# Expert weights dealt to partitions by neighbouring rows: 4 KB runs, down units of full rows, strided transposes

## The chip, the cores and the metric

The kernel runs on one core of a Trainium2 chip. The metric is the time of one execution on the device in microseconds (us), the median over several runs. The profile is that of one execution; its times are counted from the start of its span.

## What is computed

The kernel is one layer of a hybrid encoder for 512 prompt rows and 8 x 16 sample rows, 640 rows in all with 1024 channels, in float32. An input projection is followed by stick-breaking attention and a gated short convolution; both are merged and added to x. Then come the experts, which this change touches, and a gate on a per-layer input. Of the reference:

```python
def hier_moe(h, w_rg, b_rg, w_re, b_re, w_eg, w_eu, w_ed):
    ...
    gate = p_sel[..., None] * jnp.sum(jax.nn.one_hot(eidx, N_EXPERTS, dtype=jnp.float32) * w2[..., None], axis=-2)
    gate = gate.astype(h.dtype)
    out = jnp.zeros_like(h)
    for e in range(N_EXPERTS):
        y = (jax.nn.silu(h @ w_eg[e]) * (h @ w_eu[e])) @ w_ed[e]
        out = out + gate[..., e:e + 1] * y
    return out
```

There are 16 experts. The gate and up matrices are 1024 x 512, the down matrix is 512 x 1024. Each row goes to two experts of one group.

## The kernel before

**Products.** Each float32 product is made of three matmuls on rounded parts: high times high, low times high, high times low (`three`, lines 451 to 453). In the expert stage the rows of an expert (`xh`, `xl`, then `mh`, `ml`), turned so that the contraction lies on the partitions, are the stationary operand; the weights (`whi`, `wlo`), 512 columns wide, are the moving one. In the profile's names the moving operand stands first.

**Units.** Weights travel in units of 512 KB: `raw`, 128 partitions x 2 blocks x 512 columns. SyncE's queue loads a unit (`load_unit`, line 380), ScalarE makes its high part (`split_hi`, line 399, recorded at line 403), VectorE its low part (`split_lo`, line 405, recorded at line 407), TensorE uses it. In the expert stage there are 12 raw buffers and a ring of 4 slots for the parts. A unit may be split when TensorE is done with the unit four before it, and a raw buffer is loaded anew when the low part of the unit 12 before it is made. An expert has 12 units: 4 for gate, 4 for up, 4 for down. A gate or up unit holds contraction rows k and k + 1 of the blocks of 128 rows: partition p holds rows 128k + p and 128(k + 1) + p, each a run of 2 KB. A down unit holds two blocks of 128 rows and one half (512) of the 1024 output columns.

**Order.** 128 rows for each expert have been scattered to `moe_rows` by then. The order of the loop over experts is written out for each engine:

- TensorE (`expert`): gate of expert e, `hidden_rows(e - 1)` (line 2067: four transposes of `hm`, recorded at line 2071), up of e, `expert_rows(e + 1)` (line 2041: eight transposes of `xe`, line 2047), `down(e - 1)` (line 2074: both units of output half 0 into bank 2, then both of half 1 into bank 3).
- ScalarE (`expert_scalar`): high parts of up's units, `mh`, the silu, high parts of down's units, `xh`, high parts of the next gate's units 12 and 13, the copy of y's half 0 (`out_rows`, line 1061, recorded at line 1064), high parts of 14 and 15, the copy of half 1.
- VectorE (`expert_vector`): low parts in the same order, with `ml` after up's, the product `hm` after the third of down's and `xl` after the fourth.
- SyncE's queue (`expert_loads`): the next expert's rows, then the units in the order of use. GpSimd's queue stores y to `moe_out`.

Expert 0 has its own start: its rows are gathered on TensorE by products with `oh` (line 2030), and the rows of expert 1 are read from `moe_rows` once the scatter is done. After the last expert the outputs are gathered by GpSimd and added, and the last stage (norm, `w_ple_gate`, result) follows. An overflow path, for experts with more than 128 rows, stands behind `If(over > 0)`; the trace has no instruction of it.

Of the kernel before, what the change touches and what calls it, by code (L numbers as in the profile page):

```python
# [110 lines left out]
def program(nc, I, O):  # L111
    ctx = ExitStack()
    with ctx:
# [360 lines left out]
        def _(sp):  # L474
# [88 lines left out]

            gup = [I[n].rearrange("o e (k p) f -> p (o e) k f", p=P) for n in ("w_exp_gate", "w_exp_up")]
            dwn = I["w_exp_down"].rearrange("o e (k p) f -> p (o e) k f", p=P)

            def gate_up_src(e, j):
                return gup[j // 4][:, bass.ds(e, 1), 2 * (j % 4):2 * (j % 4) + 2].rearrange("p o k f -> p (o k) f")

            def down_src(e, j):  # L570
                return dwn[:, bass.ds(e, 1), 2 * (j % 2):2 * (j % 2) + 2,
                           (j // 2) * W:(j // 2 + 1) * W].rearrange("p o k f -> p (o k) f")

            sp.wait_ge(s_hn, 2 * NT)
            sp.dma_start(lnb[:, :], I["ln_ple"].to_broadcast([P, D])).then_inc(s_ln, 16)
            for j in range(4):
                load_unit(sp, Unit(U_M + j), gate_up_src(0, j))
            sp.wait_ge(s_rt, 1)
            for j in range(4, 8):
                load_unit(sp, Unit(U_M + j), gate_up_src(0, j))  # L580
            sp.wait_ge(s_sq, 2 * NT)
            for j in range(4):
                if j == 2:
                    sp.wait_ge(s_mm, 5 * (U_P + 2))
                load_unit(sp, Unit(U_M + 8 + j), gate_up_src(1, j))
            sp.wait_ge(s_scat, 16 * 2 * NT)
            sp.dma_start(xe[:, 1], Xd[C:2 * C, :]).then_inc(s_xe[1], 16)

            def expert_loads(e, par, rows_next=True):

                if rows_next:
                    sp.wait_ge(s_xt, 2 * e)
                    sp.dma_start(xe[:, 1 - par], Xd[bass.ds((e + 1) * C, C), :]).then_inc(s_xe[1 - par], 16)
                for j in range(4, 8):
                    load_unit(sp, Unit(U_M - 4 + j, NSTREAM, e), gate_up_src(e, j))
                for j in range(4):
                    load_unit(sp, Unit(U_M + 4 + j, NSTREAM, e), down_src(e - 1, j))
                if rows_next:
                    for j in range(4):
                        load_unit(sp, Unit(U_M + 8 + j, NSTREAM, e), gate_up_src(e + 1, j))  # L600

# [4 lines left out]
            for j in range(4):  # L606
                load_unit(sp, Unit(U_G - 4 + j), down_src(NE - 1, j))

            sp.wait_ge(s_flag, 1)
            over = sp.value_load(flag[0:1, 0:1], min_val=0, max_val=1)  # L610
            with sp.If(over > 0):
                sp.wait_ge(s_scatv, 16 * 2 * NT)
                with sp.Fori(0, NE) as e:
                    with sp.Fori(0, OV_TILES) as o:
                        n = e * OV_TILES + o
                        sp.wait_ge(s_o_act, 3 * n + 3)
                        sp.dma_start(xe[:, 0], Xd[bass.ds(NE * C + n * P, P), :]).then_inc(s_o_x, 16)
                        for j in range(12):
                            if j >= RING:
                                sp.wait_ge(s_o_pe, 14 * n + j - 2)  # L620
                            sp.dma_start(raw[:, j % RING], gate_up_src(e, j) if j < 8 else down_src(e, j - 8)
                                         ).then_inc(s_o_raw[j % RING], 16)
                sp.wait_ge(s_o_act, 3 * NE * OV_TILES + 3)
# [189 lines left out]
        def _(act):  # L813
# [247 lines left out]
            def out_rows(n, e, par, turn, unit):  # L1061
                act.wait_ge(s_mm, unit.mm())
                act.wait_ge(s_yo[par], 16 * turn)
                sc.activation(y[:, par, n * W:(n + 1) * W], bank[2 + n][:, :], ACT.Copy).then_inc(s_y, 1)
# [12 lines left out]
            def expert_scalar(e, par, turn, rows_next=True):  # L1077
# [10 lines left out]
                split_hi(act, u(13))  # L1088
                out_rows(0, e - 1, 1 - par, turn, u(9))
                split_hi(act, u(14))  # L1090
# [9 lines left out]
            hidden_hi(NE - 1)  # L1100
            out_rows(0, NE - 1, 1, NE // 2 - 1, Unit(U_G - 3))
            out_rows(1, NE - 1, 1, NE // 2 - 1, Unit(U_G - 1))
# [3 lines left out]
            with act.If(over > 0):  # L1106
# [4 lines left out]
                with act.Fori(0, NE * OV_TILES) as o:  # L1111
                    act.wait_ge(s_o_pe, 14 * o + 5)
                    sc.activation(si[:, :], bank[0][:, :], ACT.Silu).then_inc(s_o_act, 1)
                    act.wait_ge(s_o_free, o + 1)
                    for n in range(2):
                        act.wait_ge(s_o_pe, 14 * o + 12 + 2 * n)
                        sc.activation(y[:, 0, n * W:(n + 1) * W], bank[2 + n][:, :], ACT.Copy).then_inc(s_o_act, 1)
# [577 lines left out]
        def _(pe):  # L1695
# [371 lines left out]
            def hidden_rows(e):  # L2067
                pe.wait_ge(s_hm, e + 1)
                pe.wait_ge(s_htl, e)
                for q in range(4):  # L2070
                    ins = pe.transpose(bank[6][:, q * P:(q + 1) * P], hm[:, q * P:(q + 1) * P], ident[:, :])
                ins.then_inc(s_ht, 1)

            def down(u, e):
                pe.wait_ge(s_htl, e + 1)
                for n in range(2):
                    pe.wait_ge(s_y, 2 * e)
                    for i in range(2):
                        product(u.plus(2 * n + i), bank[2 + n][:, :], mh, ml, 2 * i, i == 0, i == 1)

# [26 lines left out]
            with pe.If(over > 0):  # L2107
                with pe.Fori(0, NE * OV_TILES) as o:
# [3 lines left out]
                    for k in range(KD):  # L2112
                        ins = pe.transpose(bank[4 + k // 4][:, (k % 4) * P:(k % 4 + 1) * P], xe[:, 0, k * P:(k + 1) * P],
                                           ident[:, :])
                    ins.then_inc(s_o_pe, 1)
                    pe.wait_ge(s_o_dve, 3 * o + 4)
                    for j in range(12):
                        if j == 8:
                            pe.wait_ge(s_o_dve, 3 * o + 5)
                            for q in range(4):  # L2120
                                ins = pe.transpose(bank[6][:, q * P:(q + 1) * P], hm[:, q * P:(q + 1) * P], ident[:, :])
# [3 lines left out]
                        a, k0, nk = (oxT, 2 * (j % 4), KD) if j < 8 else (omT, 2 * (j % 2), FE // P)  # L2125
                        out = bank[j // 4] if j < 8 else bank[2 + (j - 8) // 2]
                        for kk in range(2):
                            ins = pe.matmul(out[:, :], a[:, k0 + kk], raw[:, j % RING, kk], start=k0 + kk == 0,
                                            stop=k0 + kk == nk - 1)
                        ins.then_inc(s_o_pe, 1)  # L2130
# [35 lines left out]
```

## Time and profile before

| | |
|---|---|
| median of 3 runs | 955.45 us (953.34 to 955.79) |
| span of the profiled execution, first to last instruction | 953.1 us |
| PE busy | 879.9 us (92 %) |
| VectorE (DVE) busy | 590.8 us (62 %) |
| ScalarE (ACT) busy | 449.5 us (47 %) |
| all transfers | 201.10 MB, mean 211 GB/s |

The profile gives no time of its own for the profiled execution beside its span. PE's end times are modelled and matmuls overlap in the record, so PE is judged here by the distance from one start to the next and not by its busy time. "DMA share" is the mean busy share of the core's 16 transfer engines; it can pass 1, as packets overlap. "PEclk" is the granted clock of TensorE, 1.00 being full speed.

### The profile page before, as it was taken

Reading aid. Unit: us, or ns where it says so; the run is one execution under the profiler, and the core shown is the slowest. Engines: PE = TensorE matmul, PEld = TensorE weight load, DVE = VectorE, ACT = ScalarE, POOL = GpSimd, SP = SyncE. Lnnn points to the kernel's source line nnn. Section 1 sums busy time; section 2 is a strip of 40 time slices with the busy share of each in tenths; the row PEclk is TensorE's granted clock in tenths of the full one; section 3 lists DMA queues with packets and bytes.
Section 4 is the critical chain, followed back from the end, with each engine's and each line's share of the span. In section 5 each row is a group of like instructions: output and inputs, shape, how many; then the busy total and the mean of one; then the engine's idle time right before and its main releaser. Section 6 shows DMA issues by size and latency. Waiting matters only on the chain.

```text
span 953.1 us, 14708 instructions
## 1 busy us (share of the span) xinstructions
PE 879.9 (92%) x5287; PEld 758.1 (80%) x5287; DVE 590.8 (62%) x757; ACT 449.5 (47%) x652; POOL 110.3 (12%) x169
## 2 busy tenths in 40 slices
PE   5999999899899999999999989999999999982898
PEld 3878888788799998999878877888777777761786
DVE  5476356865434353233434676999888988984752
ACT  5412444333333333222421456888788878873431
POOL 3435620000000000000000040000000000004300
PEclk9999999999999999999999998999999999996799
DMA  8024793120455664533200779999999999996311
GB/s 312 1 89 132 221 293 110 34 78 12 129 163 177 193 183 133 199 97 107 88 23 1 243 288 376 391 394 392 391 394 391 392 392 393 391 389 247 101 45 56
DMA packets 121651, 201.10 MB, mean 211 GB/s; under 512 B 6670, under 2 KB 44206, under 8 KB 121600
## 3 DMA queue, kind: packets, MB, share of 16 engines
q1 hardware_dynamic: 112960, 170.32, 51.3%
q0 software_dynamic: 8640, 30.09, 9.3%
q8 instruction: 34, 0.56, 0.2%
q14 instruction: 17, 0.14, 0.0%
HBM read 173.08 MB, written 27.30 MB: 210 GB/s over the span
## 4 chain that ended last, share of the span: by engine, by line
PE 59%; DMA 12%; SPq 9%; DVE 8%; issue 6%; POOL 3%; ACT 3%; DVEq 0%; POOLq 0%; ACTq 0%
PE bank L451 17%; PE bank L453 16%; PE bank L452 16%; DMA raw<-in_w_exp_down 9%; SPq L383 8%; DVE wlo L407 2%; PE bank L1701 2%; ACT whi L403 2%; PE bank L1868 1%; PE bank L1815 1%; PE bank L1910 1%; DVE qn L1159 1%; DMA moe_rows<-h,slotm 1%; POOL moe_rows L753 1%; PE bank L1884 1%
## 5 line engine op out<-in xcount | busy, mean ns | idle before, releaser
L407 DVE TENSOR_TENSOR wlo<-raw,whi 128x1024 fp32r<-128x1024 f32 (+1 forms) x266 | 313.2, 1194 | 129.1 <-ACT whi L403 119.2
L403 ACT ACTIVATE whi<-raw 128x1024 fp32r<-128x1024 f32 (+1 forms) x266 | 273.4, 1035 | 170.5 <-PE bank L453 120.6
L451 PE MATMUL bank<-hh,whi 128*128 128x320 f32 x448 | 142.8, 319 | 0.0
L452 PE MATMUL bank<-hh,wlo 128*128 128x320 f32 x448 | 138.9, 310 | 0.0
L453 PE MATMUL bank<-hl,whi 128*128 128x320 f32 x448 | 138.8, 310 | 0.0
L451 PE MATMUL bank<-whi,hh 128*128 128x512 f32 x280 | 113.5, 405 | 8.8 <-DVE hl L1159 6.5
L453 PE MATMUL bank<-wlo,hh 128*128 128x512 f32 x280 | 110.7, 395 | 0.0
L451 PE MATMUL bank<-whi,xh 128*128 128x512 f32 x256 | 103.3, 404 | 7.9 <-DVE wlo L407 6.4
L452 PE MATMUL bank<-whi,hl 128*128 128x512 f32 x280 | 110.4, 394 | 0.0
L453 PE MATMUL bank<-wlo,xh 128*128 128x512 f32 x256 | 100.7, 393 | 0.0
L452 PE MATMUL bank<-whi,xl 128*128 128x512 f32 x256 | 100.5, 393 | 0.0
L451 PEld LDWEIGHTS bank<-hh,whi 128*128 128x128 f32 x448 | 84.8, 189 | 0.3 <-issue 0.3
L452 PEld LDWEIGHTS bank<-hh,wlo 128*128 128x128 f32 x448 | 84.8, 189 | 0.0
L453 PEld LDWEIGHTS bank<-hl,whi 128*128 128x128 f32 x448 | 84.4, 188 | 0.0
L451 PEld LDWEIGHTS bank<-whi,hh 128*128 128x128 f32 x280 | 53.5, 191 | 20.5 <-DVE hl L1159 7.7
L451 PEld LDWEIGHTS bank<-whi,xh 128*128 128x128 f32 x256 | 48.5, 190 | 21.8 <-DVE wlo L407 9.5
L453 PEld LDWEIGHTS bank<-wlo,hh 128*128 128x128 f32 x280 | 53.3, 190 | 11.5
L452 PEld LDWEIGHTS bank<-whi,hl 128*128 128x128 f32 x280 | 53.6, 191 | 10.2
L966 ACT ACTIVATE sg<-bank 128x320 f32<-128x320 f32 x32 | 14.0, 437 | 98.2 <-PE bank L453 98.2
L453 PEld LDWEIGHTS bank<-wlo,xh 128*128 128x128 f32 x256 | 48.5, 190 | 10.5
L452 PEld LDWEIGHTS bank<-whi,xl 128*128 128x128 f32 x256 | 48.7, 190 | 9.4
L451 PE MATMUL bank<-whi,mh 128*128 128x512 f32 x128 | 52.1, 407 | 3.0 <-DVE ml L1159 3.0
(251 smaller groups left out, 1295.5 us busy)
## 6 DMA issues: line engine op xcount, KB each, us to landing
raw<-in_w_exp_gate SPq DMA_DIRECT2D x64, 512.0 KB, 12.0
raw<-in_w_exp_up SPq DMA_DIRECT2D x64, 512.0 KB, 11.8
raw<-in_w_exp_down SPq DMA_DIRECT2D x64, 512.0 KB, 12.5
raw<-in_w_in SPq DMA_DIRECT2D x40, 512.0 KB, 6.3
moe_rows<-zero POOLq DMA_DIRECT2D x16, 512.0 KB, 13.1
kc<-in_cache_k SPq DMA_DIRECT2D x16, 512.0 KB, 5.1
vc<-in_cache_v SPq DMA_DIRECT2D x8, 1024.0 KB, 5.2
moe_out<-y POOLq DMA_DIRECT2D x16, 512.0 KB, 6.6
```

The source lines that it names most:

```text
L383: sp.dma_start(raws[u.raw], src).then_inc(s_raw[u.raw], 16)
L403: nc.scalar.activation(part(whi[:, u.slot], short), part(raws[u.raw], short), ACT.Copy).then_inc(s_hi, 1)
L407: nc.vector.tensor_tensor(out=part(wlo[:, u.slot], short), in0=part(raws[u.raw], short), in1=part(whi[:, u.slot], short).bitcast(F32), op= ...
L451: pe.matmul(out, a_hi, b_hi, start=first, stop=False, skip_group_check=True)
L452: pe.matmul(out, a_lo, b_hi, start=False, stop=False, skip_group_check=True)
L453: return pe.matmul(out, a_hi, b_lo, start=False, stop=last, skip_group_check=True)
L753: pool.indirect_dma_start(out=Xd[:, :], out_offset=bass.IndirectOffsetOnAxis(ap=slots[:, k, t:t + 1], axis=0), in_=h2[:, t, :], in_offset= ...
L966: sc.activation(sg[:, half_rows(h)], bank[5 + h][:, 0:HALF], ACT.Sigmoid).then_inc(s_gate, 1)
L1159: return ve.tensor_tensor(out=out, in0=a, in1=b, op=op)
L1701: ins = pe.transpose(out, src, idn)
L1815: pe.matmul(step_bank(n, r)[:, 0:keys_of(n)], qT[rows, p, i * P:(i + 1) * P], kT[rows, p, 0:keys_of(n)], start=True, stop=False, skip_grou ...
L1868: ins = pe.transpose(bank[kb][:, hp * P:(hp + 1) * P], kc[:, 2 * i + kb, hp * P:(hp + 1) * P], ident[:, :])
```

## The change

The contraction rows of the experts are dealt to the partitions by neighbours: in gate and up partition p holds rows 8p to 8p + 7, in down rows 4p to 4p + 3. A gate or up unit is then two neighbouring rows of a partition, one run of 4 KB. A down unit is one full row of 1024 columns per partition, also 4 KB, and carries both halves of the outputs. So TensorE runs both output halves in each down unit, into banks 2 and 3 in turn, and the copies of y wait for the last down unit (half 0 for its first three matmuls, half 1 for all six). The rows of an expert are transposed with every 8th column (every 4th for `hm`), and the products with `oh` take every 8th column of `h2`. Waits, numbers of instructions and bytes stay as they were otherwise. The core of the diff:

```diff
-            gup = [I[n].rearrange("o e (k p) f -> p (o e) k f", p=P) for n in ("w_exp_gate", "w_exp_up")]
-            dwn = I["w_exp_down"].rearrange("o e (k p) f -> p (o e) k f", p=P)
+            gup = [I[n].rearrange("o e (p q) f -> p (o e) (q f)", p=P) for n in ("w_exp_gate", "w_exp_up")]
+            dwn = I["w_exp_down"].rearrange("o e (p q) f -> p (o e) (q f)", p=P)
 
             def gate_up_src(e, j):
-                return gup[j // 4][:, bass.ds(e, 1), 2 * (j % 4):2 * (j % 4) + 2].rearrange("p o k f -> p (o k) f")
+                return gup[j // 4][:, bass.ds(e, 1), 2 * W * (j % 4):2 * W * (j % 4 + 1)].rearrange("p o c -> p (o c)")
 
             def down_src(e, j):
-                return dwn[:, bass.ds(e, 1), 2 * (j % 2):2 * (j % 2) + 2,
-                           (j // 2) * W:(j // 2 + 1) * W].rearrange("p o k f -> p (o k) f")
+                return dwn[:, bass.ds(e, 1), D * j:D * (j + 1)].rearrange("p o c -> p (o c)")
+
+            def load_rows(u, src):
+                sp.wait_ge(s_lo, u.split_before())
+                sp.dma_start(raws[u.raw].rearrange("p a c -> p (a c)"), src).then_inc(s_raw[u.raw], 16)
...
             def out_rows(n, e, par, turn, unit):
-                act.wait_ge(s_mm, unit.mm())
+                act.wait_ge(s_mm, unit.half(n))
...
-                out_rows(0, e - 1, 1 - par, turn, u(9))
+                out_rows(0, e - 1, 1 - par, turn, u(11))
...
                 for k in range(KD):
-                    ins = pe.matmul(bank[4 + k // 4][:, (k % 4) * P:(k % 4 + 1) * P], h2[:, t, k * P:(k + 1) * P],
+                    ins = pe.matmul(bank[4 + k // 4][:, (k % 4) * P:(k % 4 + 1) * P], h2[:, t, k::KD],
...
-                        ins = pe.transpose(bank[4 + half][:, q * P:(q + 1) * P],
-                                           xe[:, par, (4 * half + q) * P:(4 * half + q + 1) * P], ident[:, :])
+                        ins = pe.transpose(bank[4 + half][:, q * P:(q + 1) * P], xe[:, par, 4 * half + q::KD], ident[:, :])
...
-                    ins = pe.transpose(bank[6][:, q * P:(q + 1) * P], hm[:, q * P:(q + 1) * P], ident[:, :])
+                    ins = pe.transpose(bank[6][:, q * P:(q + 1) * P], hm[:, q::FE // P], ident[:, :])
...
             def down(u, e):
                 pe.wait_ge(s_htl, e + 1)
-                for n in range(2):
-                    pe.wait_ge(s_y, 2 * e)
-                    for i in range(2):
-                        product(u.plus(2 * n + i), bank[2 + n][:, :], mh, ml, 2 * i, i == 0, i == 1)
+                pe.wait_ge(s_y, 2 * e)
+                for i in range(4):
+                    pe.wait_ge(s_lo, u.plus(i).count())
+                    for n in range(2):
+                        three(pe, bank[2 + n][:, :], mh[:, i], ml[:, i], whi[:, u.plus(i).slot, n], wlo[:, u.plus(i).slot, n],
+                              i == 0, i == 3).then_inc(s_mm, 2 + n)
```

All expert loads go by `load_rows` in place of `load_unit`; its wait is the same. The overflow path is changed likewise.

## Rows read from the trace of the kernel before

**Rows 1.** The page, part 2: GB/s moved in 40 equal slices

```profile
GB/s 312 1 89 132 221 293 110 34 78 12 129 163 177 193 183 133 199 97 107 88 23 1 243 288 376 391 394 392 391 394 391 392 392 393 391 389 247 101 45 56
```

**Rows 2.** Timeline, TensorE, line 2071: start us, us, instruction

```profile
583.09 0.60 PE L2071 MATMUL bank<-ident,hm 128*128 128x128 f32 x4
...
653.95 0.60 PE L2071 MATMUL bank<-ident,hm 128*128 128x128 f32 x4
...
840.93 0.60 PE L2071 MATMUL bank<-ident,hm 128*128 128x128 f32 x4
...
852.30 0.60 PE L2071 MATMUL bank<-ident,hm 128*128 128x128 f32 x4
```

**Rows 3.** Windows: busy us of each engine (instructions), PEclk, DMA share, GB/s

```profile
583.09:653.95 70.86, 70.86 (x337) 58.99 (x336) 66.36 (x64) 60.41 (x72) 2.25 (x4) 1.00 1.05 391
653.95:840.93 186.98, 180.57 (x841) 146.18 (x840) 167.10 (x162) 153.81 (x181) 5.32 (x10) 1.00 1.05 392
```

**Rows 4.** Waits, 560 to 840 us: who waited for whom, us, times, longest

```profile
ACT whi L403 <- DMA raw<-in_w_exp_up: 19.4, 40, 1.1
ACT whi L403 <- DMA raw<-in_w_exp_down: 15.3, 43, 0.8
...
PE bank L451 <- DVE wlo L407: 6.4, 10, 0.8
```

**Rows 5.** Timeline, TensorE, 600 to 640 us

```profile
601.94 0.39 PE L451 MATMUL bank<-whi,xh 128*128 128x512 f32 x1
...
606.48 0.39 PE L453 MATMUL bank<-wlo,xh 128*128 128x512 f32 x1
606.71 1.03 PE L2047 MATMUL bank<-ident,xe 128*128 128x128 f32 x8
607.50 0.48 PE L451 MATMUL bank<-whi,mh 128*128 128x512 f32 x1
607.82 0.40 PE L452 MATMUL bank<-whi,ml 128*128 128x512 f32 x1
```

**Rows 6.** Transfers, 12 to 17 us, then 700 to 710 us

```profile
DMA packets 717, 2.06 MB, mean 413 GB/s; under 512 B 64, under 2 KB 64, under 8 KB 717
...
DMA packets 1888, 3.90 MB, mean 390 GB/s; under 512 B 114, under 2 KB 114, under 8 KB 1888
```

**Rows 7.** Timeline, TensorE, w_out stage

```profile
469.67 0.39 PE L451 MATMUL bank<-whi,hh 128*128 128x512 f32 x1
...
475.79 0.39 PE L451 MATMUL bank<-whi,hh 128*128 128x512 f32 x1
```

**Rows 8.** Groups by form, 600 to 860 us, VectorE then ScalarE: busy, mean ns, idle before

```profile
L407 DVE TENSOR_TENSOR wlo<-raw,whi 128x1024 fp32r<-128x1024 f32 x167 | 201.0, 1223 | 24.8 <-ACT whi L403 16.4
L1159 DVE TENSOR_TENSOR xl<-bank,xh 128x512 fp32r<-128x512 f32 x26 | 16.7, 683 | 0.0
...
L403 ACT ACTIVATE whi<-raw 128x1024 fp32r<-128x1024 f32 x166 | 175.1, 1062 | 43.9 <-DMA raw<-in_w_exp_up 19.4 <-DMA raw<-in_w_exp_down 17.3 <-PE bank L453 6.5
L1064 ACT ACTIVATE y<-bank 128x512 f32<-128x512 f32 x28 | 16.4, 584 | 0.0
```

**Rows 9.** Timeline, the stage's end, VectorE, TensorE, ScalarE; in brackets the idle time before

```profile
852.76 2.51 DVE L407 TENSOR_TENSOR wlo<-raw,whi 128x1024 fp32r<-128x1024 f32 x2 [0.20 <-ACT whi L403]
...
855.93 0.79 PE L451 MATMUL bank<-whi,mh 128*128 128x512 f32 x1 [3.03 <-DVE ml L1159]
...
863.24 0.60 ACT L1064 ACTIVATE y<-bank 128x512 f32<-128x512 f32 x1 [2.13 <-PE bank L453]
```

**Rows 10.** Line 2047: first start; weight load, ns min/median/max

```profile
572.51 1.97 PE L2047 MATMUL bank<-ident,xe 128*128 128x128 f32 x8 [4.88 <-DMA xe<-moe_rows]
...
L2047 PEld LDWEIGHTS bank<-ident,xe x120: 137/140/231, 572.5 to 828.7; 128*128 128x128 f32 x120
```

**Rows 11.** Groups by form, VectorE, 530 to 560 us: busy, mean ns

```profile
L1159 DVE TENSOR_TENSOR beats<-beats,earlier 128x80 f32<-128x80 f32 x2 | 0.5, 242 | 0.1
...
L1159 DVE TENSOR_TENSOR prod<-lg,og 128x80 f32<-128x80 f32 x1 | 0.3, 295 | 0.0
```

More of the change, by code:

```diff
@@ L576, in _ @@
             for j in range(4):
-                load_unit(sp, Unit(U_M + j), gate_up_src(0, j))
+                load_rows(Unit(U_M + j), gate_up_src(0, j))
             sp.wait_ge(s_rt, 1)
             for j in range(4, 8):
-                load_unit(sp, Unit(U_M + j), gate_up_src(0, j))
+                load_rows(Unit(U_M + j), gate_up_src(0, j))
             sp.wait_ge(s_sq, 2 * NT)
@@ L584, in _ @@
                     sp.wait_ge(s_mm, 5 * (U_P + 2))
-                load_unit(sp, Unit(U_M + 8 + j), gate_up_src(1, j))
+                load_rows(Unit(U_M + 8 + j), gate_up_src(1, j))
             sp.wait_ge(s_scat, 16 * 2 * NT)
@@ L594, in expert_loads @@
                 for j in range(4, 8):
-                    load_unit(sp, Unit(U_M - 4 + j, NSTREAM, e), gate_up_src(e, j))
+                    load_rows(Unit(U_M - 4 + j, NSTREAM, e), gate_up_src(e, j))
                 for j in range(4):
-                    load_unit(sp, Unit(U_M + 4 + j, NSTREAM, e), down_src(e - 1, j))
+                    load_rows(Unit(U_M + 4 + j, NSTREAM, e), down_src(e - 1, j))
                 if rows_next:
                     for j in range(4):
-                        load_unit(sp, Unit(U_M + 8 + j, NSTREAM, e), gate_up_src(e + 1, j))
+                        load_rows(Unit(U_M + 8 + j, NSTREAM, e), gate_up_src(e + 1, j))
             with sp.Fori(0, NE // 2 - 1) as i:
@@ L606, in _ @@
             for j in range(4):
-                load_unit(sp, Unit(U_G - 4 + j), down_src(NE - 1, j))
+                load_rows(Unit(U_G - 4 + j), down_src(NE - 1, j))
             sp.wait_ge(s_flag, 1)
@@ L620, in _ @@
                                 sp.wait_ge(s_o_pe, 14 * n + j - 2)
-                            sp.dma_start(raw[:, j % RING], gate_up_src(e, j) if j < 8 else down_src(e, j - 8)
-                                         ).then_inc(s_o_raw[j % RING], 16)
+                            sp.dma_start(raw[:, j % RING].rearrange("p a c -> p (a c)"),
+                                         gate_up_src(e, j) if j < 8 else down_src(e, j - 8)).then_inc(s_o_raw[j % RING], 16)
                 sp.wait_ge(s_o_act, 3 * NE * OV_TILES + 3)
@@ L1100, in _ @@
             hidden_hi(NE - 1)
-            out_rows(0, NE - 1, 1, NE // 2 - 1, Unit(U_G - 3))
+            out_rows(0, NE - 1, 1, NE // 2 - 1, Unit(U_G - 1))
             out_rows(1, NE - 1, 1, NE // 2 - 1, Unit(U_G - 1))
@@ L1114, in _ @@
                     act.wait_ge(s_o_free, o + 1)
+                    act.wait_ge(s_o_pe, 14 * o + 14)
                     for n in range(2):
-                        act.wait_ge(s_o_pe, 14 * o + 12 + 2 * n)
                         sc.activation(y[:, 0, n * W:(n + 1) * W], bank[2 + n][:, :], ACT.Copy).then_inc(s_o_act, 1)
@@ L2112, in _ @@
                     for k in range(KD):
-                        ins = pe.transpose(bank[4 + k // 4][:, (k % 4) * P:(k % 4 + 1) * P], xe[:, 0, k * P:(k + 1) * P],
+                        ins = pe.transpose(bank[4 + k // 4][:, (k % 4) * P:(k % 4 + 1) * P], xe[:, 0, k::KD],
                                            ident[:, :])
@@ L2120, in _ @@
                             for q in range(4):
-                                ins = pe.transpose(bank[6][:, q * P:(q + 1) * P], hm[:, q * P:(q + 1) * P], ident[:, :])
+                                ins = pe.transpose(bank[6][:, q * P:(q + 1) * P], hm[:, q::FE // P], ident[:, :])
                             ins.then_inc(s_o_pe, 1)
@@ L2124, in _ @@
                         pe.wait_ge(s_o_raw[j % RING], 48 * o + 16 * (j // RING) + 16)
-                        a, k0, nk = (oxT, 2 * (j % 4), KD) if j < 8 else (omT, 2 * (j % 2), FE // P)
-                        out = bank[j // 4] if j < 8 else bank[2 + (j - 8) // 2]
                         for kk in range(2):
-                            ins = pe.matmul(out[:, :], a[:, k0 + kk], raw[:, j % RING, kk], start=k0 + kk == 0,
-                                            stop=k0 + kk == nk - 1)
+                            if j < 8:
+                                k = 2 * (j % 4) + kk
+                                ins = pe.matmul(bank[j // 4][:, :], oxT[:, k], raw[:, j % RING, kk], start=k == 0,
+                                                stop=k == KD - 1)
+                            else:
+                                ins = pe.matmul(bank[2 + kk][:, :], omT[:, j - 8], raw[:, j % RING, kk], start=j == 8,
+                                                stop=j == 11, skip_group_check=True)
                         ins.then_inc(s_o_pe, 1)
```

## Prediction

> **What bounds the kernel now.** I read the slices of the page first: the rate row [rows 1] stands at 389 to 394 GB/s from the 26th slice on, for eleven slices on end, and this plateau is the expert stage, about 575 to 863 us of the span. The reader is to see a row that is flat, not high: transfers are at a ceiling. Next I split the stage by what TensorE does. The four transposes of `hidden_rows` (line 2071) come once per expert, so their starts are a clock of the loop [rows 2]. From 583.09 to 653.95 four experts pass, 17.72 us each; from there to 840.93 ten pass, 18.70 us each. The windows table for the two stretches [rows 3] shows the transfers equally full in both (391 and 392 GB/s, share 1.05), while PE is 70.86 of 70.86 us busy in the first and 180.57 of 186.98 in the second. So the first four experts live on weights loaded ahead, and then the transfers set the pace: 14 transfers of 512 KB per expert (12 weight units, the rows in, the outputs out) are 7.34 MB, and 7.34 MB in 18.70 us is 392.5 GB/s, the plateau.
>
> The waits in the stage [rows 4] agree: ScalarE's splits wait for weight transfers, PE waits for VectorE's low parts, which wait for those splits.
>
> PE has its own floor. Matmul follows matmul at 0.227 us (20 intervals between the first two rows of [rows 5]). The eight transposes run from 606.71 to 607.50 and the first interval after them is 0.32, which is 0.09 more than 0.227: 0.88 us, 0.11 each. An expert is 72 matmuls and 12 transposes: 72 x 0.227 + 12 x 0.11 = 17.7 us. That is the 17.72 of the fast stretch. So what faster transfers can give is 10 x (18.70 - 17.72) = **9.8 us**, and no more from this stage.
>
> **Weight transfers.** The same bytes go in half as many packets: 128 runs of 4 KB for 256 of 2 KB. What does a packet cost beside its bytes? Two stretches with full transfer engines tell [rows 6]: from 700 to 710 us, 3.90 MB in 1888 packets, mean 390 GB/s; from 12 to 17 us, when rows of x (4 KB) and w_in units (2 KB) share the queue, 2.06 MB in 717 packets, mean 413 GB/s. Bigger packets, higher rate. Some 6 % of the packets are the 4-byte ones of the semaphores. The rest come to 2.2 KB and about 3.15 KB each. All at 4 KB should do at least as well as 413, and drawn on by the same slope it would be some 425; the row at 3.15 KB is the nearer, and I take 413 to 420. An expert's bytes then take 17.5 to 17.8 us, at PE's own 17.72. A deficit of 0.05 per expert is 0.7 us over 14 experts, and the weights loaded ahead, which carried four experts at a deficit of 0.98 each (3.9 us), cover it. PE becomes the bound, and I credit all 9.8 us. The other bound is no credit at all (the rate stays at 392).
>
> The Trainium skill, "DMA: Bandwidth & Descriptors", section "Why small descriptors are slow (HBM only)", gives a fixed overhead of about 3 cycles a packet over 32-byte beats. By an estimate from that page 67 cycles for 2 KB and 131 for 4 KB are only 2.3 % apart, 401 GB/s, less than the rows show at 3.15 KB.
>
> The runs of one unit now lie 16 KB apart in memory instead of side by side. No row loads so; it can only lower the rate, and it belongs to the first rival.
>
> **Down units.** The number of matmuls and weight loads is the same (24 per expert). The output bank changes every third matmul instead of every twelfth. In the w_out stage it changes every sixth, and there 27 intervals from 469.67 to 475.79 are 0.227 us each [rows 7]: nothing. But both output banks now close in the last down unit, so ScalarE's first copy of y waits for all of it but three matmuls, and `split_hi` of units 14 and 15 are queued behind that copy. By hand, from the end of the issue of the first down unit, with 6 x 0.227 = 1.36 us a unit, 0.2 us from the next start to the release of a reader, and durations of [rows 8] (high part 1.06, low part 1.22, copy 0.58, other VectorE steps 0.68): the copy ran from 2.6 to 3.2; it now starts at 3.6 and ends at 4.2. Unit 14's high part then ends at 5.3 and its low part at 6.5; PE wants it at 6.8. Unit 15 is ready at 7.7 for 8.2. The cover is 0.3 to 0.5 us, where it was 1.5. VectorE is the tighter engine. Its work for one expert is 12 x 1.22 + 4 x 0.68 = 17.4 us of 17.72, and it now idles some 1.4 us before unit 14's low part, then runs behind its old schedule; followed around the loop it delivers the next expert's unit 12 about 0.1 to 0.3 us before PE wants it. So the wait is just covered. I charge 0.07 us per expert, **1.0 us**; ends: 0, and 0.7 us each (10 us), which is the part of the 1.4 us that no slack absorbs if VectorE keeps to 1.22 and all hand-offs are 0.1 longer.
>
> **The tail.** After the last transposes (852.30) PE waits until 855.93 [rows 2, 9]: ml comes behind the low parts of two late units (852.76, two for 2.51 us). In the new order the same hand schedule gives 4.3 us between the two instead of 3.6, as both high parts wait for the copy: **+0.7 us**. The two last copies of y follow the end of the products; the second starts when it did (863.24) [rows 9], for the first has 0.68 us of matmuls to hide in: 0. What follows (store, gather, the gate product) hangs on this end and moves with it, one for one.
>
> **Strided transposes.** Each of 120 + 64 transposes now loads its weights (the data, stationary) with 32 or 16 bytes between elements, and so do the 40 products with `oh` (80 records), which are under cover: PE stands 4.88 us waiting for the first gathered rows [rows 10] after them. The load takes 140 ns on record [rows 10]; 0.11 us from one transpose to the next is 0.86 ns for each of 128 elements. No row of PE steps over elements. The nearest row is VectorE's `prod`, 80 elements read 16 bytes apart: 295 ns against 242 for a dense tensor of 80 [rows 11], 53 ns or 0.7 ns an element, though its other operand is a repeated view too. Bounds: 0 to twice the time, 0 to 0.11 us each. The row's surcharge on 128 elements would be 0.085 us, near the upper end. I take 0 all the same, for a reason of pace: the moving side of PE reads an element every 0.44 ns (0.227 us for 512 columns), the load one in 0.86, so half of its fetches can be lost before the load feels it, while VectorE's row has a pattern of four dimensions that may be what it pays for. A gain is excluded, as the same 128 elements are read.
>
> **Sum.** -9.8 + 1.0 + 0.7 = -8.1 us, and perhaps 0.3 us off the first weight unit, which I leave out. The profiled span is 953.1 us; the median of the runs is 955.45, 2.35 above it, and I keep that: 945.0 + 2.35 = 947.3, said as **947**.
>
> **Rivals.** (A) *The transfers do not speed up*: the ceiling is bytes, or the 16 KB steps cost what the packets give. For: 392 is flat whatever mix runs. Against: 413 in [rows 6]. Then only +1.0 and +0.7 stand: about 957. Chance 0.10.
>
> (B) *Half the packet gain*: at 401 GB/s an expert's bytes take 18.3 us. The excess over PE is 14 x 0.6 - 3.9 of cover = 4.6 us instead of 9.8; with +0.7 and little of the 1.0, 955.45 - 5.2 + 1 = 951. Against it: 413. The figure of 401 is what the page above gives. Chance 0.08.
>
> (C) *Strided loads cost, and it ends slower.* Place: `expert_rows` and `hidden_rows`, 176 transposes on PE's own path once PE is the bound. At twice the time, 176 x 0.11 = 19.4 us, and 80 loads with `oh` overrun their 4.9 us of cover by up to 3.9: 947.3 + 19.4 + 3.9 - 1.0 (the order then has slack) = about 969. It decides from 8.1 / 176 = 46 ns per transpose, some 40 % more. For it: the extra 53 ns of [rows 11]. Against: the load's slower pace. The Trainium skill, "Advanced Engine Details and Errata", section "SBUF Cachelines", says reads run in full only when the next access falls in the same 16-byte line, and here none does; the rule speaks for (C), and no row here tests it on PE. Chance 0.20.
>
> (D) *VectorE becomes the bound*, at 0.7 us per expert: 947.3 + 9 = 956. Chance 0.07, the rest 0.02 slower.
>
> **How the numbers follow.** The forecast has 0.53. A difference of 0.3 % (2.9 us) is about what a measurement of this kernel tells from none. Below 952.6: forecast and (B), and a part of (C) and (D) that costs little, 0.65. Within: (A), most of (D), strides at 30 to 60 % of a load, 0.17. Above 958.3: 0.18. The range runs from 943.5 (no charge for order or tail, and a little off the start) to 960, which leaves out the dear end of (C).
>
> **What would show it.** The starts of line 2071 should be 17.7 to 17.8 us apart throughout; the rate row should fall below the ceiling's share late in the stage, with the transfers no longer full, and where they are full they should show 413 or more; ScalarE's waits should move from weight transfers to PE, at the first copy of y, with the two copies 1 to 3 us closer together; the interval of line 2047's transposes should stay 0.11 us. If their loads show 200 ns or more, (C) holds; periods of 18.7 with full transfers are (A); periods of 18.4 with idle transfers and a full VectorE are (D).

## The result, and the profile after

| | before | after |
|---|---|---|
| median of the runs, us | 955.62 (953.34 to 956.00, 4 runs) | 951.42 (949.89 to 951.68, 4 runs) |
| profiled execution's span, us | 953.1 | 950.0 |

The ratio is 0.996 (95 % interval 0.995 to 0.997): faster by 0.4 %, 4.2 us by the medians. Forecast were 8.4 us (955.45 to 947). The sign was right and the time lies in the range, but half of the gain is missing. What follows finds where it went: the expert loop gained nearly what was predicted, and most of that was paid back once, ahead of the loop.

The page of the changed kernel, its GB/s in 40 slices and the chain that ended last. They answer to [rows 1].

```profile
GB/s 313 1 89 127 224 293 115 34 78 12 133 160 179 193 186 130 199 97 109 89 23 1 210 280 394 341 409 409 413 411 412 412 411 412 412 334 205 116 45 56
...
PE 89%; DVE 5%; issue 2%; ACT 2%; POOL 1%; DMA 1%; POOLq 0%; DVEq 0%; ACTq 0%
```

The plateau is now 409 to 413 GB/s. Transfers hold 1 % of the chain (12 % before, and 9 % more of SyncE's queue) and TensorE 89 % (59 % before): the bound has changed hands.

The clock of the loop, the starts of the hidden rows' transposes (line 2073, it was 2071), from the timeline of TensorE; they answer to [rows 2].

```profile
590.99 0.63 PE L2073 MATMUL bank<-ident,hm 128*128 128x128 f32 x4
591.38 0.48 PE L451 MATMUL bank<-whi,xh 128*128 128x512 f32 x1
...
608.76 0.63 PE L2073 MATMUL bank<-ident,hm 128*128 128x128 f32 x4
...
839.82 0.63 PE L2073 MATMUL bank<-ident,hm 128*128 128x128 f32 x4
...
851.21 0.63 PE L2073 MATMUL bank<-ident,hm 128*128 128x128 f32 x4
```

From 590.99 to 839.82 14 experts pass in 248.83 us, 17.77 us each, with no slow part behind a fast one. Before it was 257.84 us. But the first of them comes 7.90 us later than before (583.09).

Windows of the stage (busy us of each engine with its instructions, PEclk, DMA share, GB/s), to set beside [rows 3].

```profile
700.00:750.00 50.00, 50.00 (x237) 41.90 (x236) 45.80 (x46) 42.17 (x51) 1.60 (x3) 1.00 1.03 412
800.00:840.00 40.00, 40.00 (x190) 33.51 (x189) 37.22 (x36) 34.42 (x41) 1.60 (x3) 1.00 1.02 410
```

PE is busy for the whole of both, where from 653.95 to 840.93 it was busy for 180.57 of 186.98 us before. The rate of 412 GB/s is what PE now asks for: 7.34 MB per expert in 17.77 us is 413. Is it also the transfers' ceiling? The time from a load's issue to its landing tells. These are the loads of up's units in two windows of the changed kernel, 626.54 to 662.09 and 768.72 to 804.27, with the number of loads and the median time to landing in us:

```profile
raw<-in_w_exp_up SPq DMA_DIRECT2D x9, 512.0 KB, 9.2
...
raw<-in_w_exp_up SPq DMA_DIRECT2D x8, 512.0 KB, 9.6
```

A queue that was faster than PE would empty, and this time would shrink. It grows instead, by 0.4 us in eight experts. So the transfers fall behind by 0.05 us per expert, need some 17.82 us for its 7.34 MB, and 412 GB/s is their ceiling too. The loads that run ahead carry the difference.

The waits from 560 to 840 us, beside [rows 4].

```profile
ACT whi L403 <- PE bank L453: 32.2, 90, 5.7
...
ACT xh L1052 <- PE bank L2033: 17.7, 2, 16.4
ACT y L1067 <- PE bank L453: 14.1, 14, 1.1
...
PE bank L451 <- issue: 4.2, 1, 4.2
```

ScalarE's splits wait for PE to free their slots and no longer for transfers, and the first copy of y waits for the last down unit, 1.0 us each time. The row of `xh` is new in size: ScalarE stands 16.4 us for the products with `oh` (line 2033). That is the lead to follow. The timeline of the changed kernel around it, first TensorE, then the weight loads of the line:

```profile
544.39 19.09 PE L2033 MATMUL bank<-oh,h 128*128 128x128 f32 x80
...
577.26 1.05 PE L2050 MATMUL bank<-ident,xe 128*128 128x128 f32 x8
582.55 0.76 PE L451 MATMUL bank<-whi,xh 128*128 128x512 f32 x1 [4.24 <-issue]
...
L2033 PEld LDWEIGHTS bank<-oh,h x80: 316/335/336, 544.2 to 562.9; 128*128 128x128 f32 x80
```

and the kernel before at the same place:

```profile
544.60 9.09 PE L2030 MATMUL bank<-oh,h 128*128 128x128 f32 x80
...
L2030 PEld LDWEIGHTS bank<-oh,h x80: 188/192/193, 544.4 to 553.3; 128*128 128x128 f32 x80
```

The 80 records take 19.09 us for 9.09: 10.0 us more, 0.125 us each; the recorded load went from 192 to 335 ns. The prediction put these products under 4.88 us of cover [rows 10]. The cover was really 3.17 us: the end of the products is 9.79 us later (563.48 for 553.69), but expert 1's first product starts at 582.55 for 575.93, 6.62 later. Why not 4.88 us, VectorE's timeline of the changed kernel shows (in brackets its idle time):

```profile
576.02 3.50 DVE L407 TENSOR_TENSOR wlo<-raw,whi 128x1024 fp32r<-128x1024 f32 x3 [1.63 <-ACT whi L403]
579.44 0.68 DVE L1162 TENSOR_TENSOR hm<-bank,si 128x512 f32<-128x512 f32 x1
580.04 1.21 DVE L407 TENSOR_TENSOR wlo<-raw,whi 128x1024 fp32r<-128x1024 f32 x1
581.17 1.28 DVE L1162 TENSOR_TENSOR xl<-bank,xh 128x512 fp32r<-128x512 f32 x2
```

Three low parts, then `hm` (which needs expert 0's last product, started at 577.03), one more low part and the two halves of `xl`: that chain ends at 582.45, and expert 1 can't start before. In the kernel before the same chain had to wait for the gathered rows itself; VectorE's timeline there, after its last low part (570.25, 1.22 us long):

```profile
574.29 0.69 DVE L1159 TENSOR_TENSOR xl<-bank,xh 128x512 fp32r<-128x512 f32 x1 [2.82 <-ACT xh L1049]
```

It had 2.82 us to spare, and 0.16 us more between the two halves. The gathered rows stopped being late after 3.2 us, and this chain was next. The profile files the wait that remains, 4.24 us, under "issue", so it names no releaser; that VectorE's chain is what ends it is read from the two times, 582.45 and 582.55.

To close the account of the profiled spans (each number is a difference of rows like those above):

| stretch | us |
|---|---|
| expert 1's first product | +6.62 |
| from there to the first hidden transposes: 14 matmuls at half the clock (0.43 apart for 0.227) where it was 7 | +1.28 |
| 14 periods (257.84 to 248.83) | -9.01 |
| last gate and up products (11.37 to 11.39) | +0.02 |
| tail wait (852.30 to 855.93, now 851.21 to 855.31) | +0.47 |
| last down products to the end of y (7.91 to 7.83) | -0.08 |
| the rest of the kernel (89.26 to 86.86) | -2.40 |
| sum | -3.10 |

The last stage before the end is not touched by the change. The same stretch is 86.9 to 89.5 us in the eight experiments below (87.3 and 89.5 in the two that keep the old order of the down units), so I put the 2.40 down to the single execution and not to the change. Its slowest gathers are what differs (three of ten at 1.93 to 2.02 us before, two of ten at 1.39 and 1.41 after, the others 0.94 to 1.00); why, no run was made for. The 1.28 is no price of the change either: behind the same wait of 4.24 us experiment 5 had 6 matmuls at half the clock and was faster there than the kernel before. Without these two the change is worth 2.0 us by its profile, against 4.2 us by the medians. That last difference is not explained. The size of the gain is not known to better than some 2 us: ten runs of experiment 5, which differs from the change in the order of two copies alone, lie between 947.74 and 956.03 us. The profile decides only on where the large terms lie.

### The profile page after: what moved, and what is told of

Same layout as the page of the kernel before. It is cut to its first block, busy times and chain, and to the rows that moved or that the text cites. A ratio compares the mean times of both kernels' runs of the same rounds, so it can differ in the third digit from the quotient of the medians.

```text
span 950.0 us, 14702 instructions
## 1 busy us (share of the span) xinstructions
PE 887.1 (93%) x5287; PEld 772.9 (81%) x5287; DVE 586.7 (62%) x757; ACT 446.7 (47%) x652; POOL 108.1 (11%) x169
## 4 chain that ended last, share of the span: by engine, by line
PE 89%; DVE 5%; issue 2%; ACT 2%; POOL 1%; DMA 1%; POOLq 0%; DVEq 0%; ACTq 0%
PE bank L451 25%; PE bank L453 25%; PE bank L452 25%; PE bank L1704 2%; PE bank L2033 2%; PE bank L1871 1%; PE bank L2050 1%; PE bank L1818 1%; PE bank L1913 1%; PE bank L1983 1%; PE bank L1887 1%; ACT whi L403 1%; DVE wlo L407 1%; PE bank L2073 1%; PE bank L1831 1%
## 5 line engine op out<-in xcount | busy, mean ns | idle before, releaser
L407 DVE TENSOR_TENSOR wlo<-raw,whi 128x1024 fp32r<-128x1024 f32 (+1 forms) x266 | 309.0, 1189 | 125.5 <-ACT whi L403 121.1
L403 ACT ACTIVATE whi<-raw 128x1024 fp32r<-128x1024 f32 (+1 forms) x266 | 269.6, 1033 | 151.6 <-PE bank L453 139.8
```

Of the source, the lines that this page charges most:

```text
L403: nc.scalar.activation(part(whi[:, u.slot], short), part(raws[u.raw], short), ACT.Copy).then_inc(s_hi, 1)
L407: nc.vector.tensor_tensor(out=part(wlo[:, u.slot], short), in0=part(raws[u.raw], short), in1=part(whi[:, u.slot], short).bitcast(F32), op= ...
```

## Experiments

Experiments 1 and 2 change the loads of expert 0 together with its `oh` products; 7 and 8 change the products alone. Experiments 1 to 4 ran beside the kernel before with a median of 954.40 us (19 runs), 5 to 8 beside it at 955.68 us (13 runs).

**1. The strided `oh` products undone.** Expert 0's gate and up go back to the old layout, and with them the `oh` products to dense columns; the other 15 experts stay as changed.

```diff
+            gup0 = [I[n].rearrange("o e (k p) f -> p (o e) k f", p=P) for n in ("w_exp_gate", "w_exp_up")]
+            def first_src(j):
+                return gup0[j // 4][:, 0:1, 2 * (j % 4):2 * (j % 4) + 2].rearrange("p o k f -> p (o k) f")
...
-                load_rows(Unit(U_M + j), gate_up_src(0, j))
+                load_unit(sp, Unit(U_M + j), first_src(j))
...
-                    ins = pe.matmul(bank[4 + k // 4][:, (k % 4) * P:(k % 4 + 1) * P], h2[:, t, k::KD],
+                    ins = pe.matmul(bank[4 + k // 4][:, (k % 4) * P:(k % 4 + 1) * P], h2[:, t, k * P:(k + 1) * P],
```

> The kernel after, but expert 0's gate and up units are loaded as before (blocks of 128 rows, 2 KB runs), and the 40 products with oh read dense columns again. It computes the whole reference. Theory (the strided weight loads of the oh products delay the stage's start by 6.6 us and cost 1.3 us more at the half clock): the 80 records take about 9.1 us instead of 19.1, the first line-2073 transposes start at 583 us instead of 591, the periods stay 17.78 us, and the time falls by 7 to 8 us below the kernel after, to about 943.5. Rival (the start is late for another reason, such as transfers or the queue's order): the oh products get short, but the first transposes stay near 590 and the time within 2 us of the kernel after.

Measured: 944.35 us (941.48 to 946.01), ratio 0.990 (0.986 to 0.993), against 951.42 for the change as given. The profile's span is 939.8. TensorE's timeline and the loads of the line in this experiment:

```profile
544.51 9.09 PE L2038 MATMUL bank<-oh,h 128*128 128x128 f32 x80
...
571.59 1.97 PE L2055 MATMUL bank<-ident,xe 128*128 128x128 f32 x8 [4.05 <-DMA xe<-moe_rows]
...
582.18 0.63 PE L2078 MATMUL bank<-ident,hm 128*128 128x128 f32 x4
...
L2038 PEld LDWEIGHTS bank<-oh,h x80: 187/192/192, 544.3 to 553.2; 128*128 128x128 f32 x80
```

The loads are back at 192 ns, the wait for the gathered rows is back (4.05), and the first hidden transposes start 8.81 us sooner than in the changed kernel. The loop's periods are unchanged, 17.77 us. So the loss ahead of the loop belongs to expert 0's start, and this version, 7.1 us below the change as given, beats both kernels. That the products are the cause and not the loads of expert 0, experiment 7 shows.

**2. The same edit alone, on the kernel before.** Only expert 0's gate and up in the new layout, and strided `oh` products.

```diff
+                sp.dma_start(raws[u.raw].rearrange("p a c -> p (a c)"),
+                             gup0[j // 4][:, 0:1, 2 * W * (j % 4):2 * W * (j % 4 + 1)].rearrange("p o c -> p (o c)")
...
-                    ins = pe.matmul(bank[4 + k // 4][:, (k % 4) * P:(k % 4 + 1) * P], h2[:, t, k * P:(k + 1) * P],
+                    ins = pe.matmul(bank[4 + k // 4][:, (k % 4) * P:(k % 4 + 1) * P], h2[:, t, k::KD],
```

> The kernel before, but expert 0's gate and up units alone are dealt by neighbours (4 KB runs), and the oh products read every 8th column. It computes the whole reference. Theory: the oh products take 19.1 us instead of 9.1, the stage starts 6 to 8 us later, and the time rises by as much, to about 962. If the later start only lets more weights arrive ahead (the loads go on meanwhile), the transfer-bound stage gives some of it back: up to 4 us, 958. Rival (strided loads are not the cause): 955 to 956.

Measured: 957.12 us (953.92 to 960.59), ratio 1.003 (1.001 to 1.005), slower by 2.7 us. TensorE's timeline of this experiment:

```profile
542.76 19.09 PE L2039 MATMUL bank<-oh,h 128*128 128x128 f32 x80
...
588.06 0.60 PE L2080 MATMUL bank<-ident,hm 128*128 128x128 f32 x4
...
841.99 0.60 PE L2080 MATMUL bank<-ident,hm 128*128 128x128 f32 x4
```

19.09 us again, with the other experts old. The expectation named 962 us, or down to 958 if the loop gave some back; it gave back. The loop now takes 253.93 us for 257.84. While PE came late, the transfers ran on, so the fast part lasts longer (eight periods at 17.73 us before the 18.7 set in, where it was four). In a stage bound by transfers a late PE gets 3.9 us back; once PE is the bound, as in the changed kernel, it gets nothing back. That is why the same 10 us cost 7.1 us there and 2.7 here.

**3. The 4 KB runs alone.** The kernel before with all expert loads in the new layout, dense transposes, the old down order.

```diff
-            gup = [I[n].rearrange("o e (k p) f -> p (o e) k f", p=P) for n in ("w_exp_gate", "w_exp_up")]
-            dwn = I["w_exp_down"].rearrange("o e (k p) f -> p (o e) k f", p=P)
+            gup = [I[n].rearrange("o e (p q) f -> p (o e) (q f)", p=P) for n in ("w_exp_gate", "w_exp_up")]
+            dwn = I["w_exp_down"].rearrange("o e (p q) f -> p (o e) (q f)", p=P)
```

> The kernel before with the new weight transfers alone: 4 KB runs; products, order of the down units, copies of y and dense transposes as before. Its weights lie in other places than the products assume, so its outputs are not the reference's; the work is the same in kind and amount. Theory (two 4 KB packets cost less than four of 2 KB, PE is the bound then): plateau at 411 to 412 GB/s, periods 17.7 us, 9 to 10 us below the kernel before, 945 to 946.5. Rival (the rate rose for another reason in the kernel after, such as its order): plateau 392, time 955.

Measured: 942.82 us (941.17 to 943.49), ratio 0.987 (0.983 to 0.991): 11.6 us. TensorE's timeline, then a window and the packets from 700 to 710 us, of this experiment:

```profile
581.25 0.60 PE L2074 MATMUL bank<-ident,hm 128*128 128x128 f32 x4
...
811.72 0.60 PE L2074 MATMUL bank<-ident,hm 128*128 128x128 f32 x4
...
700.00:750.00 50.00, 50.00 (x240) 41.55 (x239) 47.29 (x45) 43.18 (x51) 1.59 (x3) 1.00 1.03 412
DMA packets 1137, 4.13 MB, mean 413 GB/s; under 512 B 128, under 2 KB 128, under 8 KB 1137
```

13 periods of 17.73 us. The period of the changed kernel is 0.045 us longer. That is all that its 12 strided transposes and its new down order cost together in an expert, and 14 x 0.045 = 0.6 us in the stage. The credit of 9.8 us is there in full; the medians show 1.8 us more than it.

**4. Half the run, the rest of the change kept.** The same partition layout and distances in memory, but every unit in runs of 2 KB.

```diff
-            gup = [I[n].rearrange("o e (p q) f -> p (o e) (q f)", p=P) for n in ("w_exp_gate", "w_exp_up")]
+            gup = [I[n].rearrange("o e (p q) f -> p (o e) q f", p=P) for n in ("w_exp_gate", "w_exp_up")]
...
-                return gup[j // 4][:, bass.ds(e, 1), 2 * W * (j % 4):2 * W * (j % 4 + 1)].rearrange("p o c -> p (o c)")
+                return gup[j // 4][:, bass.ds(e, 1), j % 4::4].rearrange("p o q f -> p (o q) f")
```

> The kernel after, but each unit is loaded in 2 KB runs (two rows of a partition that are 4 apart, or half rows), so packets are 2 KB again while the steps between partitions stay 16 KB and 8 KB. The weights are not where the products assume, so its outputs are not the reference's. Theory (the packet's size sets the rate): plateau 392 GB/s, periods of 18.7 us once the weights loaded ahead are used up, and a time of about 951.4 + 9 less some us of the later start, 957 to 961. Rival (the layout in memory, not the packet, gives the rate): plateau 412, time 951 to 952.

Measured: 957.82 us (956.04 to 961.67), ratio 1.004 (1.002 to 1.006). Late in the stage, TensorE's timeline, a window and the packets from 800 to 810 us, of this experiment:

```profile
807.69 0.63 PE L2074 MATMUL bank<-ident,hm 128*128 128x128 f32 x4
...
826.39 0.63 PE L2074 MATMUL bank<-ident,hm 128*128 128x128 f32 x4
...
800.00:840.00 40.00, 38.06 (x177) 30.84 (x176) 35.84 (x36) 33.15 (x40) 1.06 (x2) 1.00 1.05 392
DMA packets 1817, 3.93 MB, mean 393 GB/s; under 512 B 109, under 2 KB 109, under 8 KB 1817
```

With 2 KB runs the old ceiling is back, 392 GB/s and periods of 18.7 us. The size of the packets sets the rate, not how far apart the units' runs lie. From the two rates, for one of 16 transfer engines: 2,048 B at 392 / 16 GB/s is 83.6 ns and 4,096 B at 412 / 16 is 159 ns. 75.5 ns for the second 2 KB leaves 8 ns that a packet costs beside its bytes. This takes all packets for 2 KB, while the mean before was 2.2 KB. The packets' own times in the trace agree: the median took 85 ns at 2,048 B in the kernel before, 160 ns at 4,096 B in the changed one and 9 ns at 4 B in both.

The Trainium skill, "DMA: Bandwidth & Descriptors", section "Why small descriptors are slow (HBM only)", gives about 3 cycles of overhead a packet; the estimate from it was 401 GB/s. The measurement decides: 412, and some 8 ns a packet.

**5. The first copy of y behind the splits of units 14 and 15**, in the changed kernel.

```diff
-                out_rows(0, e - 1, 1 - par, turn, u(11))
                 split_hi(act, u(14))
                 split_hi(act, u(15))
+                out_rows(0, e - 1, 1 - par, turn, u(11))
                 out_rows(1, e - 1, 1 - par, turn, u(11))
```

> The kernel after, but ScalarE makes the high parts of units 14 and 15 before both copies of y. It computes the whole reference. Theory (the copy costs only the tail, as the wait is covered inside the loop): periods unchanged at 17.78 us, the wait between the last line-2073 transposes and the next product falls from 4.1 us to 3.1 to 3.5, the time by 0.5 to 1 us, 950.5 to 951. Rival (the queue behind the copy costs PE something per expert): periods fall by 0.04 us or more towards 17.73.

Measured: 953.11 us (947.74 to 956.03), ratio 0.997 (0.996 to 0.999), not told apart from the change as given (0.996, 0.995 to 0.997); the expected 0.5 to 1 us less did not show in the time. TensorE's timeline of this experiment:

```profile
582.18 0.76 PE L451 MATMUL bank<-whi,xh 128*128 128x512 f32 x1 [4.24 <-issue]
...
589.07 0.63 PE L2073 MATMUL bank<-ident,hm 128*128 128x128 f32 x4
...
837.90 0.63 PE L2073 MATMUL bank<-ident,hm 128*128 128x128 f32 x4
...
849.29 0.63 PE L2073 MATMUL bank<-ident,hm 128*128 128x128 f32 x4
...
852.84 0.50 PE L451 MATMUL bank<-whi,mh 128*128 128x512 f32 x1 [2.92 <-DVE ml L1162]
```

248.83 us for 14 periods, to the last digit as before the edit: within the loop the copy in front of the splits costs nothing. At the tail the wait is 3.55 us (849.29 to 852.84) instead of 4.10: here the order does cost its 0.55. Expert 1's first products, from 582.18 to 589.07, take 6.89 us for 8.44 in the changed kernel and 7.16 in the kernel before, at the same wait of 4.24 us as in the changed kernel: how long the half clock lasts there is the execution's.

**6. Experiments 1 and 5 together.**

> Expert 0's gate and up in the old layout with dense oh products, and both copies of y behind the splits. It computes the whole reference. Expected: the gain of the first (7 to 8 us) and of the second (0.5 to 1) add up: about 943.5, the best of all.

Measured: 945.14 us (942.20 to 946.48), ratio 0.989 (0.986 to 0.991), the same as experiment 1 alone, where 943.5 was expected. The 0.55 us of tail don't show in the time. TensorE's timeline and a window after the tail wait show where they went in this execution:

```profile
847.18 0.80 PE L451 MATMUL bank<-whi,mh 128*128 128x512 f32 x1 [2.92 <-DVE ml L1167]
...
846.00:850.00 4.00, 2.82 (x7) 2.24 (x8) 0.89 (x2) 0.40 (x1) 0.53 (x1) 0.56 0.87 277
```

The wait is as short as in experiment 5, but the granted clock behind it is 0.56, and 14 matmuls come 0.43 us apart. After the wait of 2.92 in experiment 5 none did. What the clock does after such a wait varies from one execution to the next by more than the wait was cut.

**7 and 8. How the price depends on the stride.** The changed kernel with the columns of the `oh` products at a step of 2 elements (8 bytes), then 4 (16 bytes), for 8 (32 bytes) in the change and 1 in the kernel before. One run each.

```diff
-                    ins = pe.matmul(bank[4 + k // 4][:, (k % 4) * P:(k % 4 + 1) * P], h2[:, t, k::KD],
+                    ins = pe.matmul(bank[4 + k // 4][:, (k % 4) * P:(k % 4 + 1) * P], h2[:, t, (k // 2) * 256 + k % 2:(k // 2) * 256 + 256:2],
```

```diff
-                    ins = pe.matmul(bank[4 + k // 4][:, (k % 4) * P:(k % 4 + 1) * P], h2[:, t, k::KD],
+                    ins = pe.matmul(bank[4 + k // 4][:, (k % 4) * P:(k % 4 + 1) * P], h2[:, t, (k // 4) * 512 + k % 4:(k // 4) * 512 + 512:4],
```

> The kernel after, but the oh products read columns with a step of 2 elements (8 bytes) instead of 8 (32 bytes). The rows of expert 0 then have their channels in another order than the weights, so the outputs are not the reference's. Theory (a load slows when the next element is not in the same 16 bytes): with two elements to each 16 bytes the load is as fast as dense, 9.1 us for the 80 records. Rival (any step costs the same): 19.1 us. A cost by distance would lie between.

> As the run before, with a step of 4 elements (16 bytes), one element to each 16 bytes. The outputs are not the reference's. Theory: 19.1 us as with a step of 8. Rival (cost grows with distance): between 9.1 and 19.1, some 14 us.

Measured: 943.38 us with step 2, 950.95 us with step 4. The weight loads of the line and its timeline, step 2:

```profile
L2033 PEld LDWEIGHTS bank<-oh,h x80: 193/196/197, 542.4 to 551.8; 128*128 128x128 f32 x80
...
542.66 9.57 PE L2033 MATMUL bank<-oh,h 128*128 128x128 f32 x80
...
569.99 1.17 PE L2050 MATMUL bank<-ident,xe 128*128 128x128 f32 x8 [3.82 <-DMA xe<-moe_rows]
...
580.81 0.63 PE L2073 MATMUL bank<-ident,hm 128*128 128x128 f32 x4
```

and step 4:

```profile
L2033 PEld LDWEIGHTS bank<-oh,h x80: 309/329/332, 542.6 to 561.0; 128*128 128x128 f32 x80
...
542.80 18.70 PE L2033 MATMUL bank<-oh,h 128*128 128x128 f32 x80
```

80 records take 9.09 us at 4 bytes from element to element, 9.57 at 8, 18.70 at 16 and 19.09 at 32. This is no slope but a step, between 8 and 16 bytes. With step 2 the wait for the gathered rows is back (3.82 us) and the loop starts at 580.81 for 590.99, though expert 0's loads are those of the changed kernel. So the loss ahead of the loop is the stride's and not the loads'.

The Trainium skill, "Advanced Engine Details and Errata", section "SBUF Cachelines", says reads run in full if the next access falls in the same 16-byte line, and that two accesses to a line are enough. Two elements to a line (9.57) against one (18.70) agrees with that rule for the weight loads of these products. The transposes below, with one element to a line, keep nearly their pace.

## Why the prediction was right and wrong

**The transfers: right.** They bound the stage; the packets' cost beside their bytes was what held them at 392. The ceiling of 412 GB/s lies just under the predicted 413 to 420. The deficit of 0.05 us per expert, carried by the weights loaded ahead, is what the times to landing show; only the sign that I had named, transfers no longer full late in the stage, did not appear: their share stayed at 1.02 to 1.03 up to 840 us. PE took over as the bound at the 17.7 us that was its floor in the old fast stretch: 17.73 us in experiment 3, 17.77 in the changed kernel. Of the credit of 9.8 us the profile shows 9.0, and 0.6 of the rest is the 0.045 us an expert told above.

**The down units: the charge was wrong, its lower end right.** I charged 1.0 us for the first copy of y ahead of units 14 and 15; experiment 5 says 0. The schedule by hand found 0.3 to 0.5 us of cover, and that cover held in every expert. The alternating output banks cost nothing, as [rows 7] had said.

**The tail: right.** +0.47 us for +0.7; taking the order back (experiment 5) returns 0.55. The last copies were put at 0 and measure -0.08.

**The strided loads: here the prediction failed.** The step reads: "Each of 120 + 64 transposes now loads its weights ... with 32 or 16 bytes between elements, and so do the 40 products with `oh` (80 records), which are under cover", and it ends "I take 0 all the same". For the transposes 0 was nearly right; their loads stood at 192 and 204 ns, the second past the 200 that I had named as the sign of rival (C), and that sign was a bad one. The transposes of `xe` in the loop, from TensorE's timeline of the changed kernel, beside [rows 5], and the loads of both kinds, beside [rows 10]:

```profile
614.72 1.05 PE L2050 MATMUL bank<-ident,xe 128*128 128x128 f32 x8
615.53 0.47 PE L451 MATMUL bank<-whi,mh 128*128 128x512 f32 x1
615.84 0.40 PE L452 MATMUL bank<-whi,ml 128*128 128x512 f32 x1
...
L2050 PEld LDWEIGHTS bank<-ident,xe x120: 188/192/193, 577.0 to 828.7; 128*128 128x128 f32 x120
L2073 PEld LDWEIGHTS bank<-ident,hm x64: 198/204/210, 590.8 to 851.4; 128*128 128x128 f32 x64
```

Eight transposes of `xe` (32 bytes between elements) pass in 0.81 us and the next interval is 0.31, where it was 0.79 and 0.32. The four of `hm` (16 bytes) take 0.39 us from their start to the next product (590.99 to 591.38); in the kernel before it was 0.35, from 583.09 [rows 2] to this row:

```profile
583.44 0.48 PE L451 MATMUL bank<-whi,xh 128*128 128x512 f32 x1
```

0.01 and 0.04 us together come to about the 0.045 us by which the period of the changed kernel exceeds experiment 3's, so nothing is left for the new order of the down units. The recorded load grew from 140 to 192 and 204 ns, and the pace hardly followed it.

For the products the 0 was off by 0.125 us a record, 10.0 us in all. That is above the upper end I had given (0.11), because I never gave the products a row of their own: the load of line 2030 stood at 192 ns before, at one record each 0.114 us, and its price was judged by the transposes' row. "Under cover" failed as well. The cover was 3.17 us and not 4.88, since I read the length of PE's wait for the late rows and did not ask what else ran beneath it. What comes out is 6.6 us in the profile (experiment 1: 7.1 us by the medians) for the 0 in the sum. With dense `oh` products and all else that bears on the loop as in the change, experiment 1 measured 944.35 us, 10 us under the kernel before, where 8.4 had been forecast.

**The rivals.** (C) had the mechanism, but the place the wrong way round: it priced the 176 transposes at 19.4 us, where the stride costs some 0.6 us, and gave the 80 loads with `oh` 3.9 us, where they cost 6.6. (B) named 951 us, and 951.42 was measured; that is luck, for the cause is another: the rate is 412, not 401, and the periods 17.8, not 18.3. A time that agrees proves no mechanism; the periods do. (A) and (D) are out: the rate rose, and PE stands nowhere in the loop for VectorE.

**Open.** Why a strided load hides behind a transpose and not behind a product. The `oh` products have two records each where a transpose has one, and their recorded load was 192 ns when dense where that of a transpose was 140; no run separates loading from multiplying there. Nor is it shown where the rest of the 4.2 us by the medians lies.

## What to carry to other kernels

When a stage is held by transfers, look at the bytes per run before the bytes: 4 KB for 2 KB gave 5 % of rate here, and the gain ends at the floor of the next engine, which a stretch that lives on data loaded ahead already shows. Before a cost is put "under cover", list everything that must also happen in that wait: its cover ends where the second latest chain is due, not where the wait does. And where a layout makes a product's stationary operand step through memory, keep two elements within 16 bytes, or leave the one stage that has no slack in the old layout, as experiment 1 does.

## What the runs showed of the hardware

- A weight load of the `oh` products doubles in step, not in slope: 0.114, 0.120, 0.234 and 0.239 us a record at 4, 8, 16 and 32 bytes between elements.
- Transposes that load with the same 32 bytes keep their pace (0.79 before, 0.81 us after, for eight), though the recorded load grows from 140 to 192 ns. With 16 bytes four take 0.39 us for 0.35, at 204 ns a load.
- A packet costs about 8 ns beside its bytes: 392 GB/s at 2 KB, 412 GB/s at 4 KB; at 2 KB, partitions whose runs lie 16 KB apart cost nothing more (392 in experiment 4 as before).
- After a wait of PE the time at the lower clock varied from one execution to the next at the same length of wait. After the tail wait matmuls came 0.43 us apart, the pace of 1.2 GHz, for 7 intervals in the kernel before (3.03 us idle), none in experiment 5 (2.92) and 14 in experiment 6 (2.92); after 4.24 us ahead of the loop for 14 in the changed kernel and 6 in experiment 5. Differences below 3 us in the end of one profile are not evidence.
